# Two value tiles in the search, the norm in the projections' block, thirds, quarters and halves

### What is the reference?

```python
h = x * (1 + sc_m) + sh_m                      # modulation, per sequence
# layer 1: one input projection, then the search for the best 256 keys
z = h @ W['w_in_odd'][j]
q, k, v, qi, ki, wi = split_cols(z, [1024, 256, 256, 512, 64, 8])
wi = wi * IDX_W_SCALE
dots = einsum('bqhd,bkd->bqhk', qi, ki)        # indexer, 8 heads
score = einsum('bqhk,bqh->bqk', relu(dots), wi)
_, idx = lax.top_k(where(adm, score, NEG_INF), 256)
o = softmax-attention of q over k[idx], v[idx] with a relative bias
x = layer_norm(DN_ALPHA * x + g_m * (o @ W['w_out_odd'][j]), g, b)
h = x * (1 + sc_f) + sh_f
out = (silu(g) * a) @ w_out                    # a, g: causal conv of h @ w_in
x = layer_norm(DN_ALPHA * x + g_f * out, g, b)
```

### Which lines change?

- Layer 1's 256 value columns become two more tiles (`VALUES`, `VALUES + 1`) at the end of `ODD_ORDER`, in the three-product form: per tile 9 token blocks x 8 k x 3 = 216 matmuls of 128 columns, with `hh` or `hl` as the stationary side. `ODD_TILES` is 17, and ACT moves the two tiles out in three pieces each.
- The indexer's 8 head weights are computed by `index_weights` from `hT`, plain four-byte matmuls of 8 columns, 2, 3 and 4 token blocks behind the three thirds of the entry.
- The block of the norm and that of the values are gone: `odd_tiles` runs the norm at its start. Its first two tiles run by thirds (`entry`), each after the halves of its `low`.
- The tiles beside the search sit at twelve steps (2, 4, 7, 9, 12, 15, 17, 20, 22, 25, 28, 30) in place of ten (1, 4, ..., 28). Modulation has four buffers for its quarters.
- In every `Norm`: a square root of one column at ACT's start; root 2 ahead of high 1; `low` in two halves of four k, and modulate 2 in two halves with its low halves between them.
- In `down_stage`: `xh` and `xl` in four pieces: third 0 in two halves of k, third 1, third 2.
- The save of `xT` comes after the norm, behind the third tile's weights on SP's list.

```diff
@@ down_stage
+    pieces = [(0, slice(0, HALF)), (0, slice(HALF, KT))] + [(t, slice(0, KT)) for t in range(1, NTOK)]
-            for k in range(KT):
-                nc.scalar.activation(xh[:, k], rhs[:, k], ACT.Copy).then_inc(S["x_hi"], 1)
+            for t, ks in pieces:
+                cols = slice(t * NT, (t + 1) * NT)
+                nc.scalar.activation(xh[:, ks, cols], rhs[:, ks, cols], ACT.Copy).then_inc(S["x_hi"], 1)
...
-            for k in range(KT):
-                if k in (1, 4):
-                    low(0, k // 4)
+            for n, (t, ks) in enumerate(pieces):
+                if n in (0, 3):
+                    low(0, n // 3)
@@ Norm.scalar
+        act.wait_ge(S["folded"], 1)
+        nc.scalar.activation(self.rs[:, 0:1], m.eps[:], ACT.Sqrt)
         square(0)
...
         square(2)
+        root(2)
         high(1)
-        root(2)
         high(2)
@@ Norm.vector
-        low(1)
+        low(1, 0)
+        low(1, 1)
         normed(2)
-        modulate(2)
-        low(2)
+        if self.final:
+            modulate(2)
+        else:
+            modulate_by_halves(2)
@@ odd_mixer
-                    norm_stage(m, 0, 1, split=(hh, hl), ahead=[(wv[:], d["wov"], wv_loaded, None, None)])
-                    odd_values(m, qd, wv, wv_loaded, v, wi)
-                odd_tiles(m, hh, hl, qd, kd, ki, qi, v, wi, raw, sels, spare, find, btile, bias_loaded[0])
+                norm = Norm(m, 0, 1, v[:].rearrange("p a n -> p (a n)")[:, 0:N], split=(hh, hl))
+                odd_tiles(m, norm, wvi, hh, hl, qd, kd, ki, qi, v, wi, raw, sels, spare, find, btile, bias_loaded[0])
@@ tiles and steps
-ODD_ORDER = (10, 11, 12, 13, 14, 8, 9, 0, 1, 2, 3, 4, 5, 6, 7)
+VALUES = 15
+ODD_ORDER = (10, 11, 12, 13, 14, 8, 9, 0, 1, 2, 3, 4, 5, 6, 7, VALUES, VALUES + 1)
-TILE_STEPS = 3
+TILE_AT = tuple(2 + i * 13 // 5 for i in range(12))
-        QUARTERS, NB, QK = 4, 3, KT // 4
+        QUARTERS, NB, QK = 4, 4, KT // 4
@@ odd_tiles, PE
+                def entry():
+                    for n, (i, t) in enumerate(ENTRY):
+                        if i == 1 and t == 0:
+                            pe.wait_ge(S["w_lo"], 2)
+                        if n >= OWN_BANKS:
+                            pe.wait_ge(S["moved"], n - OWN_BANKS + 1)
+                        for k in range(KT):
+                            if i == 0 and k % HALF == 0:
+                                pe.wait_ge(norm.S["low"], KT // HALF * t + k // HALF + 1)
...
+                        if i == 1:
+                            index_weights(*BLOCKS[t])
+                def values(i):
+                    pe.wait_ge(S["w_lo"], i + 1)
+                    for t, (first, last) in enumerate(((0, 4), (4, 8), (8, 9))):
...
+                            for k in range(KT):
+                                for q, (x, w) in enumerate(((hh, wh), (hh, wlo), (hl, wh))):
+                                    mm = nc.tensor.matmul(to, x[:, k, b * P:b * P + size], w[:, i % 2, k],
+                                                          start=k == q == 0, stop=k == KT - 1 and q == 2)
```

More of the change, by code:

```diff
@@ L287, in __init__ @@
         tag = f"{layer}{part}"
-        names = ("folded", "centred", "squared", "summed", "mean", "root", "inv", "normed", "h", "hi", "low", "y_act",
+        names = ("folded", "centred", "squared", "summed", "mean", "root", "inv", "normed", "h", "h_last", "hi", "low", "y_act",
                  "y_dve", "stored")
@@ L436, in vector @@
         centre(2)
-        low(0)
+        low(0, 0)
+        low(0, 1)
         inverse(1)
@@ L673, in entry @@
                         pe.wait_ge(S["w_lo"], b + 1)
-                    pe.wait_ge(norm.S["low"], t + 1)
-                    mm = product(bank, b, hh, hl, slice(t * NT, (t + 1) * NT), range(KT), range(KT), KT)
+                    for half in range(KT // HALF):
+                        pe.wait_ge(norm.S["low"], KT // HALF * t + half + 1)
+                        ks = range(HALF * half, HALF * half + HALF)
+                        mm = product(bank, b, hh, hl, slice(t * NT, (t + 1) * NT), range(KT), ks, KT)
                     mm.then_inc(S["u_ready"], 1)
@@ L2314, in through @@
             return past + (h // 2 + 1) * 2 * len(s.chunks) - (h % 2 == 0)
+        ENTRY = [(i, t) for t in range(NTOK) for i in range(2)]
+        BLOCKS = ((0, 2), (2, 5), (5, 9))
+        WI_BANK = 7
         with nc.Block() as block:
@@ new lines, in index_weights @@
+                def index_weights(first, last):
+                    pe.wait_ge(S["wi_loaded"], 16)
+                    for b in range(first, last):
+                        n = P if b < 8 else TS
+                        for k in range(KT):
+                            mm = nc.tensor.matmul(ps[0:n, WI_BANK, HEADS * b:HEADS * (b + 1)], norm.hT[:, k, b * P:b * P + n],
+                                                  wvi[:, k], start=k == 0, stop=k == KT - 1)
+                        mm.then_inc(S["wi_ready"], 1)
@@ new lines, in values @@
+                def values(i):
+                    pe.wait_ge(S["w_lo"], i + 1)
+                    for t, (first, last) in enumerate(((0, 4), (4, 8), (8, 9))):
+                        n = NTOK * i + t
+                        pe.wait_ge(S["moved"], n - OWN_BANKS + 1)
+                        for b in range(first, last):
+                            size = P if b < 8 else TS
+                            to = ps[0:size, n % OWN_BANKS, (b - first) * P:(b - first + 1) * P]
+                            for k in range(KT):
+                                for q, (x, w) in enumerate(((hh, wh), (hh, wlo), (hl, wh))):
+                                    mm = nc.tensor.matmul(to, x[:, k, b * P:b * P + size], w[:, i % 2, k],
+                                                          start=k == q == 0, stop=k == KT - 1 and q == 2)
+                        mm.then_inc(S["ready"], 1)
@@ L2394, in late_turn @@
                     turned_rows(nc, ps, m, OWN_BANKS + 2, 8 * n, rows[:, n % 2]).then_inc(S["turned"], 1)
-                for i in range(ODD_TILES):
+                norm.tensor(pe)
+                pe.wait_ge(S["w_lo"], 1)
+                entry()
+                for i in range(2, ODD_TILES):
                     if i == INDEX_TILES:
                         index_scores()
-                    tile(i)
+                    if ODD_ORDER[i] < VALUES:
+                        tile(i)
+                    else:
+                        values(i)
                     chunk = i - INDEX_TILES
@@ L2409, in _, with values, index_weights, tile @@
                     act.dma_start(to, d["c_idx"]).then_inc(S["c_loaded"], 16)
[L2411 removed]
+                def values(i):
+                    cols = slice((ODD_ORDER[i] - VALUES) * P, (ODD_ORDER[i] - VALUES + 1) * P)
+                    for t, to in enumerate((v[:, 0:4, cols], v[:, 4:8, cols], v[0:TS, 8, cols])):
+                        n = NTOK * i + t
+                        act.wait_ge(S["ready"], n + 1)
+                        src = ps[:, n % OWN_BANKS].rearrange("p (a m) -> p a m", a=4) if t < 2 else \
+                            ps[0:TS, n % OWN_BANKS, 0:P]
+                        nc.scalar.activation(to, src, ACT.Copy).then_inc(S["moved"], 1)
+                def index_weights():
+                    act.wait_ge(S["wi_ready"], 9)
+                    nc.scalar.activation(wi[:, 0:8], ps[:, WI_BANK, 0:8 * HEADS].rearrange("p (a m) -> p a m", a=8),
+                                         ACT.Copy, scale=IDX_W_SCALE).then_inc(S["wi_moved"], 1)
+                    nc.scalar.activation(wi[0:TS, 8], ps[0:TS, WI_BANK, 8 * HEADS:9 * HEADS], ACT.Copy,
+                                         scale=IDX_W_SCALE).then_inc(S["wi_moved"], 1)
+                def tile(i, part=None):
                     j = ODD_ORDER[i]
[L2413 to L2414 removed]
+                    if j >= VALUES:
+                        return values(i)
+                    for t in range(NTOK) if part is None else (part,):
+                        n = NTOK * i + t if part is None else ENTRY.index((i, t))
                         act.wait_ge(S["ready"], n + 1)
@@ L2449, in add @@
                             .then_inc(S["added"], 1)
-                for i in range(INDEX_TILES):
+                norm.scalar(act)
+                for i, t in ENTRY:
+                    tile(i, t)
+                index_weights()
+                for i in range(2, INDEX_TILES):
                     tile(i)
@@ L2456, in _ @@
                     add(step)
-                    if step % TILE_STEPS == 1 and late < ODD_TILES:
+                    if step in TILE_AT:
                         tile(late)
@@ L2553, in search @@
                         third = narrow(2, bit)
-                        if step % TILE_STEPS == 1 and late < ODD_TILES:
+                        if step in TILE_AT and late < ODD_TILES:
                             low(late)
@@ L2561, in _ @@
                 chain.issue(nc.vector.memset(find.count[:], 0.0))
```

(4 more changed lines are left out.)

98 lines of the change are left out of this document (50 added, 48 removed).

### What does the profiler show before the change?

One profiled execution on the slowest core, in us unless ns is written; L12 is line 12 of the kernel. 1 busy time (PEld: TensorE's weight loads), 2 busy tenths in 40 slices (PEclk: granted clock), 3 DMA queues, 4 the chain that ended last, 5 costly groups with the idle time before them and its releaser, 6 DMA issues. The chain is left out here.

```text
span 3209.6 us, 44361 instructions
## 1 busy us (share of the span) xinstructions
PE 2958.1 (92%) x16977; PEld 2582.1 (80%) x16977; DVE 1508.3 (47%) x2633; ACT 927.8 (29%) x1881; POOL 363.9 (11%) x388
## 2 busy tenths in 40 slices
PE   7999899988999999999869887598979999999996
PEld 3467568686999999999757466376969999999995
DVE  1024566435543453535523688563364525435354
ACT  1113343222420221202213567665133202112122
POOL 0000000000111111111000000373001111111110
PEclk8998889889999999999989998799999999999998
DMA  8430000010111111111020132401101111111111
GB/s 334 135 130 1 20 8 1 1 53 27 40 41 51 46 41 51 36 56 38 22 87 20 57 134 73 124 1 55 60 27 46 40 53 46 42 51 38 54 40 56
DMA packets 50395, 179.45 MB, mean 56 GB/s; under 512 B 6088, under 2 KB 12808, under 8 KB 45096
## 3 DMA queue, kind: packets, MB, share of 16 engines
q1 hardware_dynamic: 47904, 173.85, 16.4%
q10 hardware_dynamic: 2344, 3.61, 0.6%
HBM read 163.31 MB, written 13.51 MB: 55 GB/s over the span
## 5 line engine op out<-in xcount | busy, mean ns | idle before, releaser
L647 PE MATMUL ps<-t_hh,t_wh 128*128 128x352 f32 x2112 | 684.6, 324 | 12.4 <-DVE t_hl L426 12.4
L647 PE MATMUL ps<-t_hl,t_wh 128*128 128x352 f32 x2112 | 679.6, 322 | 0.0
L647 PE MATMUL ps<-t_hh,t_wlo 128*128 128x352 f32 x2112 | 679.2, 322 | 0.0
L756 DVE TENSOR_TENSOR t_wlo<-t_wraw,t_wh 128x1024 fp32r<-128x1024 f32 (+2 forms) x152 | 164.7, 1085 | 764.2 <-POOL t_wh L624 764.2
L647 PEld LDWEIGHTS ps<-t_hh,t_wh 128*128 128x128 f32 x2112 | 398.3, 189 | 13.7 <-DVE t_hl L426 13.5
L647 PEld LDWEIGHTS ps<-t_hl,t_wh 128*128 128x128 f32 x2112 | 398.9, 189 | 0.2
L647 PEld LDWEIGHTS ps<-t_hh,t_wlo 128*128 128x128 f32 x2112 | 398.0, 188 | 0.0
L731 ACT ACTIVATE t_u<-ps 128x320 f32<-128x320 f32 (+1 forms) x352 | 123.0, 389 | 920.0 <-PE ps L647 861.8
L647 PE MATMUL ps<-t_sh,t_wh 128*128 128x352 f32 x1056 | 341.3, 323 | 2.2 <-DVE t_xT L831 1.7
L647 PE MATMUL ps<-t_sh,t_wlo 128*128 128x352 f32 x1056 | 340.8, 323 | 0.0
L647 PE MATMUL ps<-t_sl,t_wh 128*128 128x352 f32 x1056 | 340.8, 323 | 0.0
(11 more groups left out here) (289 smaller groups left out, 4627.6 us busy)
## 6 DMA issues: line engine op xcount, KB each, us to landing
t_wraw<-in_wfi SPq DMA_DIRECT2D x88, 512.0 KB, 3.6
t_wada<-in_wada SPq DMA_DIRECT2D x32, 1024.0 KB, 6.4
t_bdsa<-in_wada SPq DMA_DIRECT2D x32, 512.0 KB, 5.3
t_wraw<-in_wfo SPq DMA_DIRECT2D x32, 384.0 KB, 3.2
t_wraw<-in_wfo SPq DMA_DIRECT2D x32, 320.0 KB, 2.9
t_bdsa<-in_wo SPq DMA_DIRECT2D x15, 512.0 KB, 5.1
t_xT<-in_xT SPq DMA_DIRECT2D x1, 4224.0 KB, 19.9
x_scratch<-t_xT SPq DMA_DIRECT2D x1, 4224.0 KB, 17.5
```

Source lines behind the costliest of these rows:

```text
L647: mm = nc.tensor.matmul(ps[:, bank, 0:NT], w[:, b, k], x[:, slots[k], cols], start=k == n == 0, stop=k == total - 1 and n == 2)
L756: nc.vector.tensor_tensor(wlo[:, b, 0:k], raw[:, b, 0:k], wh[:, b, 0:k].bitcast(F32), ALU.subtract) \
```

### How fast was the old version?

| | us |
|---|---|
| median of 3 runs | 3212.12 |
| lowest, highest | 3207.34, 3213.68 |
| the profiled execution, device time | 3211.7 |
| its span, first to last instruction | 3209.6 |

### What happened to the run time?

Run time went down by 2.3%.

| | before | after |
|---|---|---|
| median of 5 runs | 3210.25 | 3138.36 |
| lowest, highest | 3207.34, 3213.68 | 3132.48, 3140.41 |
| the profiled execution, device time | 3211.7 | 3132.5 |
| its span | 3209.6 | 3130.7 |

The ratio is 0.977, with a 95% interval from 0.9756 to 0.9783: the change takes off 71.9 us. The forecast was 3118 with a range of 3106 to 3138, so the median lies at its upper end (3138.4 against 3138), 20 us above the forecast.

What follows compares the result with a forecast made beforehand. TensorE, busy 92% of the span, was taken to bound the kernel, except in the search, where VectorE's steps did. Terms 1.3 + 7.4 + 17.5 + 52.6 + 15.1 = 93.9 gave span 3115.7, time 3118, range 3106 to 3138 us.

Steps and rivals of the forecast that it cites:

- The final norm: Last norm: an early one-column root draws the table load ahead of the squares, off the path; gains 1.3 us.
- the fourth buffer: Search: four buffers for modulation's quarters put the queue two transfers ahead, so VectorE's cast waits go, -30.3 us.
- C: Rival: in the search four buffers only move the quarters' wait, TensorE's tile takes 17.5 us, +21, time 3139; chance 0.10.
- E: Rival: every piece in down stages and norms trips on a neighbouring wait, half the gain remains, time 3130; chance 0.09.
- The down stages: Both down stages: TensorE starts earlier because third 0's low part is made in pieces; 3.7 us twice, 7.4.
- The head weights: Layer 1's entry: 72 small four-byte products, 144 records at 0.11 us each, add 15.8 us.
- The FFN entries: Norms ahead of the FFNs: first tiles run by thirds as low halves come; gains 8.2 and 9.3 us, 17.5 together.
- 0.066 per value product: Search: value matmuls of 128 moving columns start every 0.066 us, 14.3 us a tile, 28.5 for both.
- rival B: Value tiles are bound by their stationary side, 0.111 us each, 48 us, +13, time 3131; chance 0.12.
- +2 where two-step pairs leave TensorE late: Search: allowance of +2 us for tiles only two steps apart, within the last move's forecast of -15.1.
- the clock in the entry: Layer 1's entry: first-tile units priced at 3.82 us, later index thirds at 3.81; last index third 52.6 us earlier.
- F: Rival: TensorE runs at half clock through the search, +138 us there, time 3272, slower than before; chance 0.02.

Runs made afterwards that it cites:

- the kernel with pairs and rows: Changed kernel with both value tiles computed together (256 moving columns) and head weights as 16 stationary columns with h streaming by; median 3110.42, ratio 0.9697.

### Why was the prediction right in part?

**Right, and by its own steps.** The final norm (-1.7 for 1.3), the tail from the last move to the attention (31.2, as forecast), the end of the norm (the first index product at 1583.3; forecast near 1591 less the 8.2 of unchanged code, 1583), and the fourth buffer (waits 3.7 instead of 30.3). With the waits gone and 14.3 us to most tiles C is out, and with 24.2 of 26.2 us in the down stages, the FFN entries and the final norm E is out too.

**Right in number, partly by luck.** The down stages gave 3.9 and 4.0 for 3.7 each. But third 0 itself ended only 2.7 us earlier in layer 0 (18.2 to 15.5 us behind the attention's last product) and 3.4 in layer 1; the rest is the second third, which now runs at full clock, and that was in no step. (The step's own sum, 651.8 and 6, is 657.8, not the 658.3 that it goes on with.) The head weights themselves took 3.5, 6.0 and 6.2 for 15.8. The price of 0.11 was put on all 144 records; the last 16 have a stationary side of only 32 columns and start every 0.053, and what that saved the half clock in the second group took back.

**Right in mechanism, sized a little high.** The FFN entries gave 7.5 and 7.1 where 8.2 and 9.3 were forecast. I had the last half low stick out by half a unit; in the trace TensorE waits 1.75 for third 1 and not at all for third 2.

**The step that failed: 0.066 per value product.** It was the forecast's weakest number, a line drawn through 352 and 258 moving columns down to 128. Such a line holds only while the moving side is the longer of the two. Below that the stationary side's load stands alone, and it was rival B that said so: 0.111 for 0.112 measured, 48 us for 45.9, +13 for the +14.3 that the search lost against the forecast. The two ways to 0.066 were one: the line through both rows gives 0.066 at 128 columns (not the 0.061 written there), and 0.053 and 0.012 are its two parts. The row that pointed the other way was the turn, 0.11 for two moving columns: I read it as the price of small four-byte products, while it fits the load of 128 stationary columns. And B's "nothing at 128 columns is in the trace" was a gap in my reading. The code line of the earlier trace rows has one-pass products of 130 columns too, in a stretch at half clock, and they start as far apart as those of 258:

```profile
266.97 0.41 PE L1336 MATMUL ps<-t_swabh,t_swaident 128*128 128x130 f32 x1
267.18 0.41 PE L1336 MATMUL ps<-t_swabl,t_swaident 128*128 128x130 f32 x1
...
272.12 0.42 PE L1336 MATMUL ps<-t_swabh,t_swaident 128*128 128x258 f32 x1
272.33 0.42 PE L1336 MATMUL ps<-t_swabl,t_swaident 128*128 128x258 f32 x1
```

```profile
262.60:269.50 6.90, 6.89 (x32) 5.86 (x32) 2.33 (x8) 2.38 (x12) 2.55 (x4) 0.50 0.00 0
```

At half clock the same trace has 352 columns start every 0.293, so by their ratio the moving side of 130 would take 0.108, not 0.21 (an estimate). This says at half clock what the value tiles then showed at full clock.

**And the term beside it, "+2 where two-step pairs leave TensorE late".** The value pace is not the whole of the 14.3. In the run with 64 stationary columns the values start every 0.060, below the 0.066 of the forecast, and only 8.5 us come back; 5.8 are still missing. TensorE's own cycle is 14.3 a tile, as forecast, but two cycles took 19.2 and 20.4: each has 3 us of idle time at a bank and a stretch at half clock behind it (3.4 and 6.9 us). Moving the steps takes both away and gave 6.0 us, in the kernel with pairs and rows. So about 8.5 belong to the pace and about 6 to the steps. B's +13 for +14.3 is closer than its reasoning: it allowed a slack of 6, and had no loss at banks.

The Trainium skill ("TensorE: Matmul & The Clock Gate", section "LDWEIGHTS (loading the stationary operand)") puts the load at P/1.2 ns, 107 ns for 128 columns; this case agrees for 128 columns at full clock (0.112), and at half clock the measured 0.213 is twice the page's figure. For 64 columns, 53 ns by the same section of the Trainium skill, no run here shows the load alone: the 0.060 is the moving side's. The same page of the Trainium skill, section "Back-to-back issue gap", has 81 ns for 128 moving columns; here the runs have 0.112, and the measurement decides.

**The second step that failed: the clock in the entry.** I counted the head weights as time on TensorE at full clock, and the tiles behind them at 3.82 a unit, as if TensorE, once at full clock and never idle, would stay there. It did not: 4.4 us in the first two tiles and 3.0 in the three behind them, against the 7.1 that the entry lost. "Busy" in the profile says nothing on this: the share was 100% in all stretches at 0.82 and 0.74.

**The sum.** +14.3 in the search, +7.1 in the entry, +2.9 at the FFN entries, -1.1 at the rest, and -8.2 of unchanged code: 15 us between the forecast's span of 3115.7 and the profiled 3130.7. Against the median it is 20; the other 5 us can be the unchanged code at its long value, which no profile of those executions shows. No single rival had both misses: B had part of the first, and the upper part of the range was there for C and E, which didn't come. That the time ends at the range's edge and not beyond it is luck.

**The clock as a rival.** No rival had the clock fall in the entry, where it did. F had it fall in the search; there the granted clock rose, from 0.92 to 0.97.

### What carries over to other kernels?

In the one-pass products here the pace at full clock is that of the longer side: the moving columns (0.060 us for 128, 0.12 for 256, 0.159 for 352) or the load of the stationary columns (0.112 us for 128). Before work goes from one form to another, count both, and put side by side whatever shares a stationary block. And when one bound is lifted (here the wait for a buffer), work out at once how much of the freed time the next engine has, by its own cycle with all its idle stretches in it.

### What did the runs show of the hardware?

- The load of a stationary side of 128 columns takes twice as long at half the granted clock: 0.111 at 0.99, 0.213 at 0.50 (64 moving columns).
- With 128 moving columns in the one-pass format the pace is 0.112 for 128 stationary columns and 0.060 for both 64 and 32. Four-byte products of 8 moving columns start every 0.11 with 128 stationary columns and every 0.053 with 32.
- The value tiles with 64 moving columns ran 6 us at full clock (2.4 GHz) and then over 70 us at half (1.2 GHz); with 128 moving columns they ran 46 us at full clock. Behind groups of 32, 48 and 64 four-byte records of 8 columns or towards their end the clock went to half, for 3.4, 6.9 and 6.8 us, and behind 18 of them (2.1 us) the mean of 8.7 us was 0.80. The busy share was 1 in all these stretches: it does not tell the clock, and the wide products behind the narrow ones paid too.
